# MoE router of a two-layer decoder trunk: fourteen result-free TensorE matmuls taken out

**Profiler page.** One profiled execution on the slowest core, in us unless ns is written; L12 is line 12 of the kernel. 1 busy time (PEld: TensorE's weight loads), 2 busy tenths in 40 slices (PEclk: granted clock), 3 DMA queues, 4 the chain that ended last, 5 costly groups with the idle time before them and its releaser, 6 DMA issues.

```text
span 1503.8 us, 21390 instructions
## 1 busy us (share of the span) xinstructions
PE 1489.9 (99%) x6987; PEld 1233.0 (82%) x6987; DVE 1226.8 (82%) x1171; ACT 1029.6 (68%) x1021; POOL 22.9 (2%) x19
## 2 busy tenths in 40 slices
PE   8999999999999999999999999999999999999998
PEld 7888888888888878888888888888888888888886
DVE  6895655445885779889899889989988988988988
ACT  6555544345556467787688688778878778878775
POOL 0000000000000030000000000000000000000001
PEclk9999999999999989999999999999999999999999
DMA  9973565356752389799999999989989989989997
GB/s 336 321 254 127 195 196 184 109 182 230 245 175 97 128 313 407 253 397 408 345 372 408 384 344 408 411 315 408 410 319 408 408 320 408 408 324 402 407 354 273
DMA packets 219747, 465.87 MB, mean 310 GB/s; under 512 B 14720, under 2 KB 39464, under 8 KB 219704
## 3 DMA queue, kind: packets, MB, share of 16 engines
q1 hardware_dynamic: 217984, 458.97, 82.7%
q0 software_dynamic: 1632, 6.33, 1.2%
q10 hardware_dynamic: 88, 0.02, 0.0%
HBM read 449.52 MB, written 15.73 MB: 309 GB/s over the span
## 4 chain that ended last, share of the span: by engine, by line
PE 96%; DMA 1%; DVE 1%; issue 1%; ACT 0%; SPq 0%; DVEq 0%; ACTq 0%
PE bank L889 66%; PE bank L1247 19%; PE bank L1203 2%; PE bank L868 1%; PE bank L870 1%; PE bank L869 1%; DMA w_raw<-in_moe_w 1%; PE bank L952 1%; PE bank L899 1%; PE bank L1187 0%; PE bank L936 0%; PE bank L1177 0%; PE bank L1012 0%; PE bank L1090 0%; PE bank L1074 0%
## 5 line engine op out<-in xcount | busy, mean ns | idle before, releaser
L1286 DVE TENSOR_TENSOR w_lo<-w_raw,w_hi 128x2048 fp32r<-128x2048 f32 (+1 forms) x444 | 768.9, 1752 | 87.7 <-ACT w_hi L534 70.8
L534 ACT ACTIVATE w_hi<-w_raw 128x2048 fp32r<-128x2048 f32 (+1 forms) x444 | 657.5, 1492 | 208.6 <-PE bank L889 99.0
L889 PE MATMUL bank<-w_hi,hT_hi 128*128 128x512 f32 (+1 forms) x1424 | 388.4, 394 | 2.6 <-ACT w_hi L528 1.4
L889 PE MATMUL bank<-w_hi,hT_lo 128*128 128x512 f32 (+1 forms) x1424 | 379.7, 388 | 0.0
L889 PE MATMUL bank<-w_lo,hT_hi 128*128 128x512 f32 (+1 forms) x1424 | 379.3, 388 | 0.1
L889 PEld LDWEIGHTS bank<-w_hi,hT_lo 128*128 128x128 f32 x1424 | 266.6, 188 | 56.2 <-DVE hT_lo L1301 0.2
L889 PEld LDWEIGHTS bank<-w_lo,hT_hi 128*128 128x128 f32 x1424 | 266.6, 188 | 56.1 <-DVE w_lo L1281 0.3
L889 PEld LDWEIGHTS bank<-w_hi,hT_hi 128*128 128x128 f32 x1424 | 260.6, 188 | 54.8 <-ACT w_hi L534 2.0
L528 ACT ACTIVATE w_hi<-w_raw 128x2048 fp32r<-128x2048 f32 (+2 forms) x100 | 169.9, 1702 | 152.3 <-PE bank L889 111.6
L1281 DVE TENSOR_TENSOR w_lo<-w_raw,w_hi 128x2048 fp32r<-128x2048 f32 (+2 forms) x100 | 202.2, 2028 | 88.1 <-ACT w_hi L528 87.0
L1247 PE MATMUL bank<-w_hi,hiddenM_hi 128*128 128x512 f32 x448 | 139.5, 392 | 0.0
(11 more groups left out here) (278 smaller groups left out, 838.7 us busy)
## 6 DMA issues: line engine op xcount, KB each, us to landing
w_raw<-in_moe_w SPq DMA_DIRECT2D x672, 512.0 KB
w_raw<-in_w_in SPq DMA_DIRECT2D x64, 512.0 KB
w_raw<-in_dense_w SPq DMA_DIRECT2D x44, 512.0 KB
w_raw<-in_dense_w SPq DMA_DIRECT2D x44, 256.0 KB
w_raw<-in_w_out SPq DMA_DIRECT2D x16, 512.0 KB
x_by_slot<-x_residual SPq DMA_DIRECT2D x12, 512.0 KB, 9.6
w_raw<-in_w_pool_proj SPq DMA_DIRECT2D x8, 512.0 KB
w_raw<-in_w_attn_proj SPq DMA_DIRECT2D x8, 512.0 KB
```

What stands on the lines that cost most here:

```text
L534: act.activation(whi[:, m % SLOTS, 0:n], raw8[m % 8][:, 0:n], ACT.Copy).then_inc(s_hi, 1)
L889: ins = pe.matmul(dst[t], a[:, k0 + k, t * P:(t + 1) * P], b[:, k, :], start=start and part == 0 and k == 0, stop=stop and part == 2 and k ...
L1286: dve.tensor_tensor(wlo[:, m % SLOTS, 0:n], raw8[m % 8][:, 0:n], whi[:, m % SLOTS, 0:n], ALU.subtract).then_inc(s_lo, 1)
```

**Starting point.**

| what | value |
| --- | --- |
| median of three runs | 1503.12 us (1502.07 to 1504.45) |
| the profiled execution: its time / its span | 1505.61 / 1503.8 us |
| PE busy | 1489.9 us, 99% of the span |
| DVE / ACT busy | 82% / 68% |
| mean granted TensorE clock | 0.996 of full |
| all 14 matmuls of L1139 | between 524.8 and 535.7 us |

**Computes.**

```python
def moe_swiglu(h, w_router, w1, w3, w2):
    logits = jnp.einsum('bsd,de->bse', h.astype(jnp.float32), w_router.astype(jnp.float32))
    top_v, top_i = lax.top_k(logits, TOP_K_EXPERTS)
    top_w = jax.nn.softmax(top_v, axis=-1)
    gate = jnp.sum(jax.nn.one_hot(top_i, N_EXPERTS, dtype=jnp.float32) * top_w[..., None], axis=-2)
    gate = gate.astype(h.dtype)
    y = jnp.zeros_like(h)
    for e in range(N_EXPERTS):
        y = y + gate[..., e:e + 1] * swiglu(h, w1[e], w3[e], w2[e])
    return y
```

**Change tried.** The function `keep_busy` and its three calls are removed. Nothing else is edited; lines after 1135 get lower numbers.

```diff
@@ -1133,13 +1133,7 @@
                 if k == KC_D - 2:
                     x_T(2, 0)
                 down_d(k, (1,))
-            def keep_busy(n, b):
-
-                for _ in range(n):
-                    pe.matmul(bank[b][:], aThi[:, 0, 0:P], aThi[:, 0:2, :], start=True, stop=True)
-
             layer(1, LAYER1, first=lambda: x_T(2, 1))
-            keep_busy(4, 5)
             x_T(3, 1)
@@ -1154,7 +1148,6 @@
             for t in range(TT):
                 ins = pe.transpose(bank[5][:, t * E:t * E + E], lgT[:, t * P:t * P + P], cst[0:E, C_ID:C_ID + E])
             ins.then_inc(s_rl, 1)
-            keep_busy(7, 0)
             pe.wait_ge(s_mk, 1)
@@ -1162,7 +1155,6 @@
             pe.matmul(bank[6][:, E:2 * E], ones, tmp8[:, 0, :], start=False, stop=True).then_inc(s_pos, 1)
             pe.matmul(bank[7][:, 0:E], ones, tmp8[:, 0, :], start=True, stop=False)
             pe.matmul(bank[7][:, 0:E], ones, tmp8[:, 1, :], start=False, stop=True).then_inc(s_pos, 1)
-            keep_busy(3, 0)
```

**Forecast.** The prediction took TensorE to bound the kernel, 96% of the span. Its terms 0 + 0.3 + 0.9 gave +1.2 us; on the median 1503.12 that is 1504.3, rounded up to 1504.5 us, range 1502.0 to 1508.0.

**Outcome.** About level: a run takes 0.17% more time than it did.

| | before | after |
| --- | --- | --- |
| median | 1502.59 us | 1505.61 us |
| lowest to highest | 1500.00 to 1504.64 | 1505.21 to 1506.66 |
| runs | 12 | 12 |
| profiled execution, time / span | 1505.61 / 1503.8 | 1505.46 / 1503.6 |

The ratio of after to before is 1.0017, 95% interval 1.0010 to 1.0025: slower, by 3.0 us between the medians and about 2.6 by the ratio. The forecast was 1504.5 us, +1.4, "the same" within 0.2%; the measured time lies inside its range, and the size is about half of what came. Two things stand out. The two *profiled* executions take the same time: the one of before, 1505.61 us, is longer than all twelve of its other runs. And the twelve runs of before are spread over 4.6 us, in two heaps (1500.0 to 1502.1 and 1503.1 to 1504.6), where those of after lie within 1.5 us, above them all.

A forecast was written before the change was run, and what follows sets the result against it.

The forecast's parts named there:

- The removed work in the queue: All fourteen result-free matmuls lie under VectorE's work in the router; removing them gains 0 to 0.03 us, taken as 0.
- first step: Mask sums' ten short passes at half clock, 0.21 us apart, make `select` and the gather later: +0.3 us.
- The clock falls ahead of the mask sums: In the router, TensorE's clock is already low when the mask sums start at 533.63, instead of falling at 537.0.
- Second step: The gather's 32 matmuls all at half clock take 6.7 us instead of 5.79: +0.9 us.
- Third step: Clock's return in the first job's dense matmuls: the full +1.2 us delay stays, 0.6 if the return keeps its moment.
- It reaches the end: After the router TensorE is busy without a gap, so the +1.2 us late at 545 us stays to the end.
- signs of being wrong: Clock full at 533.6 to 537, fall at the logits, rise much after 548.6, or equal span despite a later job.
- Put on the median: The profiled execution's +1.2 us added to the median 1503.12 gives 1504.3, rounded up to 1504.5 us.
- slower rival: Past 0.2% slower: earlier executions mostly kept full clock through the gather; median pays 4.0 + 0.6, 1507.7 us; chance 0.27.
- first rival: Router's low stretch missing or shorter in some earlier runs, now in every one: slower past 0.2%, 1507.7 us; chance 0.27.
- the change doesn't move the clock: Rival: the fall comes in the gather at 537.0 as before, nothing paid or won, 1503.1 us; chance 0.15.
- small gain: Rival: fall and rise both come earlier, low stretch 533.6 to 543.8, net -1.1, 1502.0 us; chance 0.1.

**Why the prediction was right and wrong.**

*The removed work in the queue, 0 to 0.03 us.* Right in the price, and nothing moved up. Of the gaps, 1.4 and 2.1 us came as forecast; the third, 0.9 us ahead of the gather, is 0.14. It was read at full clock, against the prediction's own first step, which has the mask sums at half; without the three alone, where the mask sums still ran at full clock, it is 0.84. That nothing is won is also in the result: no run of after is below 1505.

*The clock falls ahead of the mask sums.* Right in the trace (533.27); the 12 runs, all at a mean clock of 0.995 or less, show a long fall each, though not its place. Which of the groups holds it: the seven (5 of 5 fall without them), and the three, without which a fall behind the mask sums is likelier (9 of 11). I had given the work to the seven alone.

*First step, mask sums, +0.3.* Right: VectorE goes on at 535.20, 0.39 later than before, of which 0.1 is the later end of the mixer.

*Second step, gather, +0.9.* 6.89 - 5.79 = 1.1 us. Of the 0.2 more, 0.07 lies in its first step (536.15 to 536.43 is 0.28), and 0.1 in 31 steps of 0.213 that the prediction had rounded to 0.21. The job's first matmul starts at 543.85, 1.37 us later against the mixer's end, where 1.2 was forecast.

*Third step, the rise.* I took the full 1.2 us and kept 0.6 as the low end. The low end was right in this pair: the clock came back at 546.93 though the job began later, and 0.56 us were left at the second chunk. In the kernel without the seven it came back at 550.01, so a late rise exists too.

*It reaches the end.* Not in this pair: B was 0.63 shorter, the spans are equal though the job starts later, and that was one of the prediction's own signs of being wrong. It forecast the distance to the end "the same to a few tenths"; it scatters by 1.9 us from trace to trace. No cover stands behind it, for A + B goes with A in the traces, and in the runs the delay is there: after is 1505.6, the executions of before with the long fall are 1504.6 on average, 1.0 more. That is between my 0.6 and 1.2.

*Put on the median: the step that failed.* I carried the difference of two executions with a fall over to the median, as if the median execution of before had a long one, and rounded up by 0.2 us for the case that it hadn't. It had none: of 80 executions 55 are without it, and of the twelve in the table about half. With the change these pay most of the price of a low stretch. Forecast in the slower rival for this price: 4.0 us. Measured: 3.5 us in A (23.31 against 19.8), 3.1 us between the two sorts of execution (1504.6 - 1501.5). Taken apart so, the change costs 1.0 us by the fall that is earlier and 55/80 x 3.1 = 2.1 by the fall that is more frequent; the medians differ by 3.0. This is the same set of times sorted in two and no check of its own, and with the twelve runs of the table the two shares are about 1.5 each. So between half and two thirds of the slowdown is the first rival, which I had at 0.27, with the right point of decision ("more than about half of the executions of before run the gather at full clock") and the right sign for it, the spread of the runs. Against it I had set that the spread of 2.4 us is less than 4.0; three runs were too few for that: twelve spread over 4.6. That 1505.6 lies in the forecast's range is owed to the width that this rival gave the range, not to the sum.

*The other rivals.* That the change doesn't move the clock, and the small gain, are out: every one of the 12 runs is slower than all twelve of before, and the trace has the fall 3.7 us earlier with the rise at nearly the same moment. The rule on gaps would have left the clock where it was, since the change opens none of the length that it warns of; the clock didn't stay.

**What to carry to other kernels.**

A result-free matmul is worth nothing in the queue and may be worth microseconds in the clock: ask what TensorE has in columns, not in busy time, around a stretch of small work. Put the padding into waits first, for a matmul there costs nothing at full clock and up to 0.43 us once the clock has fallen. Here the waits alone left a long fall in one of 11, and three matmuls more inside the small work cost nothing that can be seen (A 19.79 against 19.83). Where a kernel has such a stretch, its runs may come in heaps; list them with their mean clock before a single profiled execution is carried over to a median, and count how often a fall comes and not only what it costs.

**What was not expected of the hardware.**

- Part of the padding can be worse than none: without the seven, but with the three, 1507.56 us; without all, 1505.61 (both against a before of 1502.4 to 1502.6).
- Time filled with 128-column passes held the clock no better here than idle time: 11 of 11 with the fall, and 12 of 12 in the changed kernel.
- The clock fell during the last eight matmuls, behind the wait of 2.45 us, in three of the ten traces that have the wait, and in none of the three where it was filled. So few traces don't show that the wait is the cause.
- The 128-column matmuls of the gather never brought the clock back once it was low (6.9 us at half clock in after), but in the kernel without the four it was still full when they had all run.
